# Two transformer layers of a long kernel: the last gate tile goes ahead of the compressed turn, and the scaled residual is made later and in three pieces

### What is the reference?

```python
for l in range(DEPTH):
    proj = h @ w_in[l]
    nq, nkv, ngate, gq, gk, gv, glr, gog, pu = jnp.split(proj, split_points, axis=-1)
    mixed = jnp.concatenate([
        nsa_mixer(nq, nkv, ngate, ...),          # 384 wide: compressed, selected and window attention
        gla_mixer(gq, gk, gv, glr, gog, ...),    # 384 wide: o * norm_g * silu(gog)
        pool_mixer(pu, pool_w[l], pool_scale[l]),# 256 wide
    ], axis=-1)
    h = layer_norm(DEEPNORM_ALPHA * h + mixed @ w_out[l], ln1_g[l], ln1_b[l])
    ff = jnp.square(jax.nn.relu(h @ w_up[l])) @ w_down[l]
    h = layer_norm(DEEPNORM_ALPHA * h + ff, ln2_g[l], ln2_b[l])
```

### What does the change do?

TensorE makes the tile `T_OG + 2` straight after `T_OG + 1`, in bank 7 in place of bank 0, ahead of both compressed turns, the transposes of the last pair and the pooling product; before, it came behind those four. Bank 7 holds attention scores until the last exponentials have read them, so TensorE waits for these first. ScalarE evacuates the tile ahead of `high_mix` of tiles 3 and 4, not behind that of 6 and 7. GpSimd, which scaled all eight residual tiles in one instruction as soon as the pooling product was done, now also waits until VectorE has all eight low parts of the mix, and scales in three instructions (two tiles, two tiles, four tiles). VectorE waits for the first piece before it adds the first output tile, for the third before it shifts all of `m_all`, and the semaphore counts four per layer.

```diff
--- before.py
+++ after.py
@@ -94,7 +94,7 @@
 IN1_ORDER = [T_LR, T_GK, T_GQ + 1, T_GQ, T_GV, T_GV + 1, T_GV + 2, T_KC, T_KS, T_VC, T_KW, T_Q, T_Q + 1, T_Q + 2, T_VS, T_VW,
              T_PU, T_PU + 1, T_OG, T_OG + 1, T_OG + 2]
 IN1_NTH = {t: j for j, t in enumerate(IN1_ORDER)}
-IN1_BANKS = [0, 1, 2, 3] + [1, 2, 0] * 4 + [1] + [0] * 4
+IN1_BANKS = [0, 1, 2, 3] + [1, 2, 0] * 4 + [1] + [0] * 3 + [7]
 IN1_ALONE = 4
 CMP_AFTER = 9
 OUT1_ORDER = [3, 4, 6, 7, 5, 0, 1, 2]
@@ -1302,12 +1302,13 @@
                 values(3)
                 turn(4)
                 one(T_OG + 1)
+                pe.wait_ge(attn_exp, base + 6)
+                one(T_OG + 2)
                 compressed_turn(0)
                 values(4)
                 compressed_turn(1)
                 turn(5)
                 pooled_out()
-                one(T_OG + 2)
                 compressed_out()
                 values(5)
 
@@ -1955,6 +1956,7 @@
                 copy_out(4)
                 copy_ptc(1)
                 copy_pt(5)
+                evac(T_OG + 2)
                 high_mix(lambda k: act.wait_ge(gla_mixed, 3 * l + k - 2), (3, 4))
                 act.wait_ge(pool_done, l + 1)
                 for g in range(4):
@@ -1963,7 +1965,6 @@
                                         scale=pcol(f"pool_scale{l}", g // 2, r)), pool_mixed)
                 tell.settle()
                 high_mix(lambda k: None, (6, 7))
-                evac(T_OG + 2)
                 give(10)
                 high_mix(lambda k: act.wait_ge(gla_mixed, 3 * l + k - 2), (5,))
                 copy_out(5)
@@ -2435,12 +2436,13 @@
                     g = first + t
                     if t == 2:
                         dve.wait_ge(shift_done, m + 1)
+                        dve.wait_ge(m_scaled, 4 * (m // 2) + 3)
                         tell.settle()
                         tell(dve.scalar_tensor_tensor(m_all[:, :, 0:S], over(bank(5, 0, S), KT), -float(KT), m_all[:, :, 0:S], ALU.mult, ALU.add),
                              shifted)
                         tell.settle()
                     dve.wait_ge(tile_done, g + 1)
-                    dve.wait_ge(m_scaled, m + 1)
+                    dve.wait_ge(m_scaled, 4 * (m // 2) + (4 if m % 2 else 1))
                     tell(dve.scalar_tensor_tensor(m_all[:, t, 0:S], bank(BANK[g], 0, S), 1.0 / W_SCALE, m_all[:, t, 0:S], ALU.mult, ALU.add),
                          *evac_value(g))
 
@@ -3244,8 +3246,10 @@
                 tell(pool.tensor_tensor(pool_d, pool_d, pool_u[:, :, 16:272], ALU.subtract), pooled)
 
                 pool.wait_ge(pool_done, l + 1)
-                tell.settle()
-                tell(pool.tensor_scalar(m_all[:, :, 0:S], h1, ALPHA, None, ALU.mult), m_scaled)
+                pool.wait_ge(x_ready, 8 * (3 * l + 1) + 8)
+                tell.settle()
+                for lo, hi in ((0, 2), (2, 4), (4, KT)):
+                    tell(pool.tensor_scalar(m_all[:, lo:hi, 0:S], h1[:, lo:hi, :], ALPHA, None, ALU.mult), m_scaled)
                 gather(f"out1_{l}", 2 * l)
                 layer_norm(2 * l, 1, l)
                 hidden_low(FT1 * l, FT1, f_relu, f_relu, 4, f1_hi, f1_lo, f_sq, S)
```

### What does the profiler show before the change?

How to read it: one execution, slowest core, us unless ns; L and a number is a source line. 1 busy time by engine, 2 the same in 40 slices (tenths; PEclk the granted TensorE clock), 3 DMA queues, 4 the chain that set the end, 5 groups by cost and what they waited for, 6 DMA issues and landing times.

```text
span 1395.5 us, 31671 instructions
## 1 busy us (share of the span) xinstructions
PE 1372.0 (98%) x13503; PEld 1174.4 (84%) x13503; DVE 1052.0 (75%) x1395; ACT 831.9 (60%) x1283; POOL 550.6 (39%) x449
## 2 busy tenths in 40 slices
PE   9999999999999999999999999999999999999997
PEld 7778888888778888888778888889888788888887
DVE  6897885557797884567887898756978765798853
ACT  5684554337675544446895756545776777575652
POOL 0144995122056991225210575603213211366610
PEclk9999999999999999999999999999999999999999
DMA  9543566554343666534336365552643333366551
GB/s 363 184 145 128 172 212 211 189 166 151 123 147 105 234 213 211 185 103 166 126 118 242 123 215 193 182 191 93 218 146 122 107 122 137 137 242 212 191 172 31
DMA packets 37020, 234.66 MB, mean 168 GB/s; under 512 B 4752, under 2 KB 7824, under 8 KB 10384
## 3 DMA queue, kind: packets, MB, share of 16 engines
q1 hardware_dynamic: 36880, 232.63, 48.7%
HBM read 231.57 MB, written 1.05 MB: 167 GB/s over the span
## 4 chain that ended last, share of the span: by engine, by line
PE 79%; DVE 11%; ACT 4%; issue 3%; POOL 1%; DMA 1%; SPq 0%; ACTq 0%; DVEq 0%; POOLq 0%
PE psum L733 22%; PE psum L734 22%; PE psum L735 22%; DVE low L2402 4%; ACT high L1733 2%; PE psum L818 1%; PE psum L819 1%; PE psum L820 1%; DMA raw<-stream 1%; PE psum L943 1%; PE psum L939 1%; POOL h L3215 1%; POOL m L3213 1%; DVE arena L2509 1%; ACT m L2135 0%
## 5 line engine op out<-in xcount | busy, mean ns | idle before, releaser
L2402 DVE SCALAR_TENSOR_TENSOR low<-raw,high 128x2048 f16<-128x2048 f32 (+5 forms) x247 | 532.4, 2162 | 188.2 <-ACT high L1733 187.6
L733 PE MATMUL psum<-u,high 128*128 128x256 f16 (+2 forms) x2008 | 552.7, 275 | 0.4 <-ACT arena L1719 0.3
L735 PE MATMUL psum<-u,low 128*128 128x256 f16 (+2 forms) x2008 | 552.4, 275 | 0.0
L734 PE MATMUL psum<-u,high 128*128 128x256 f16 (+2 forms) x2008 | 552.4, 275 | 0.0
L1733 ACT ACTIVATE high<-raw 128x2048 f16<-128x2048 f32 (+4 forms) x248 | 417.3, 1686 | 121.3 <-PE psum L735 88.6
L733 PE MATMUL psum<-arena,high 128*128 128x256 f16 (+2 forms) x1112 | 304.7, 274 | 1.3 <-DVE arena L2919 1.0
L735 PE MATMUL psum<-arena,low 128*128 128x256 f16 (+2 forms) x1112 | 304.7, 274 | 0.0
L734 PE MATMUL psum<-arena,high 128*128 128x256 f16 (+2 forms) x1112 | 304.7, 274 | 0.0
L733 PEld LDWEIGHTS psum<-u,high 128*128 128x128 f16 x2008 | 196.5, 98 | 33.4 <-issue 4.5
L734 PEld LDWEIGHTS psum<-u,high 128*128 128x128 f16 x2008 | 196.7, 98 | 29.0 <-issue 0.7
L735 PEld LDWEIGHTS psum<-u,low 128*128 128x128 f16 x2008 | 196.6, 98 | 28.1
(11 more groups left out here) (368 smaller groups left out, 1836.5 us busy)
## 6 DMA issues: line engine op xcount, KB each, us to landing
raw<-stream SPq DMA_DIRECT2D x206, 1024.0 KB, 4.8
raw<-stream SPq DMA_DIRECT2D x8, 768.0 KB, 4.2
raw<-stream SPq DMA_DIRECT2D x5, 512.0 KB, 3.6
raw<-stream SPq DMA_DIRECT2D x2, 896.0 KB, 4.5
con<-consts SPq DMA_DIRECT2D x1, 1437.0 KB, 12.2
h<-x_t SPq DMA_DIRECT2D x2, 512.0 KB, 6.0
raw<-stream SPq DMA_DIRECT2D x2, 448.0 KB, 5.5
misc<-small SPq DMA_DIRECT2D x1, 512.0 KB, 13.5
```

Of the source, the lines that this page charges most:

```text
L733: pe.matmul(out, w_hi, x[0], start=start, stop=False)
L734: pe.matmul(out, w_hi, x[1], start=False, stop=False)
L735: return pe.matmul(out, w_lo, x[0], start=False, stop=stop)
L2402: tell(dve.scalar_tensor_tensor(low[:, at:at + w], raw[:, off:off + w], W_SCALE, high[:, at:at + w], ALU.mult, ALU.subtract), split_ready ...
```

### How long did it take before?

| | before |
|---|---|
| median of 3 runs | 1397.73 us (1397.54 to 1397.87) |
| the profiled execution's own time | 1397.55 us |
| its span in the profile | 1395.5 us |
| PE busy | 1372.0 us, 98% |
| DVE busy | 1052.0 us, 75% |
| ACT busy | 831.9 us, 60% |
| POOL busy | 550.6 us, 39% |
| granted TensorE clock | 0.998 of full speed |

### Faster or slower?

Run time went up by 0.78%.

| | before | after |
|---|---|---|
| median | 1397.69 us (1397.43 to 1397.93, 6 runs) | 1409.36 us (1405.66 to 1412.28, 6 runs) |
| ratio, with 95% interval | | 1.0078 [1.0059, 1.0097] |
| profiled execution, its span | 1397.55, 1395.5 us | 1412.22, 1410.2 us |

The change makes the kernel slower by 11.7 us in the median. The six runs after lie in two groups: three at 1405.7 to 1406.8 us with a mean granted clock of 0.998 or 0.999, and three at 1411.9 to 1412.3 us with 0.994. The profiled one is of the second group.

What follows compares the result with a forecast made beforehand. TensorE was taken as the limit nearly everywhere, but fed just in time by ScalarE's chain at the output projection. Plus 1.5 us in each of two layers, 3.0 us in all, gave 1400.7 us, range 1397.6 to 1402.6.

Steps and rivals of the forecast that it cites:

- its smaller step: Ahead of the output projection: VectorE's low part of mix tile 0 comes late and TensorE waits, plus 1.5 us per layer.
- the late scaling costs nothing: Residual: GpSimd's three pieces end near 114, 115.3 and 118 us, before the addition and shift need them; given no cost.
- the mix chain: Output projection: ScalarE's copies start 1.9 us later, mix tile 0's low part about 1.6 us; plus 1.5 us per layer.
- two such terms, 3.0 us: Both layers: the mix chain's delay of 1.5 us in each makes the whole predicted cost, plus 3.0 us.
- The other side that the prediction named: Both layers: without GpSimd collisions TensorE keeps its 0.9 us in each, giving 1396.0 us; chance of faster 0.07.

### Why was the prediction wrong, though its smaller step was right in kind?

The main cause of the measured outcome: GpSimd's scaling of the residual was moved to a place where VectorE makes the low parts of weight slots, and these low parts held it up. The scaling took 9.09 us in place of 5.64. VectorE's shift of the residual (the instruction over all of `m_all` that subtracts a mean and needs all three pieces) started at 121.9 in place of 117.1 us, and the layer norm behind it, which TensorE needs, came late. With this part of the change alone each layer was 3.13 us longer and the kernel took 1403.70 us, against 1398.03 us for the kernel before beside it. With the whole change each layer was 4.31 us longer, 8.6 us in all; with the two low parts under the scaling cut short, the same kernel was only 0.94 us longer per layer and took 1399.24 us. In each of the five altered kernels the first layer grew by what this shift came late, within 0.03 us: 4.34 us late and 4.31 us longer with the whole change, 3.15 and 3.13 with the residual's part alone, 1.35 and 1.34 with the gate tile's move alone, 1.03 and 1.00 without GpSimd's wait, 0.96 and 0.94 with the low parts cut short.

**That the late scaling costs nothing: wrong, and this is the step that failed.** The prediction let GpSimd's three pieces end near 114, 115.3 and 118 us, ahead of the addition and the shift that use them. It took them in proportion from the 5.64 us of one instruction, as if VectorE's work beside them did not matter. They started when foreseen, at 112.7 us, but the last ended at 121.8 us. The rows tell why: VectorE's first low part runs from 112.5 to 114.8 us, its second from 116.9 to 119.2 us, and both kept their 2.28 us. The first piece, 1.51 us long when the low parts are cut short, took 3.40 us and ended 1.4 us behind the first low part; the last piece, 2.78 us long when they are cut short, took 4.26 us and ended 2.6 us behind the second one. The kernel before held the warning: there one of VectorE's four low parts of the mix, made while GpSimd scaled, took 3.86 us where the median of that line is 0.42 us. The source view of that line has it, first of before and then of after (count, then ns min/median/max):

```profile
L2428 DVE TENSOR_TENSOR arena<-arena x16: 409/415/3862, 102.6 to 412.4; 128x256 f16<-128x256 f32 x16
```

```profile
L2429 DVE TENSOR_TENSOR arena<-arena x16: 415/418/426, 105.1 to 424.0; 128x256 f16<-128x256 f32 x16
```

The prediction used the collision only as a gain to be had where it was, and did not ask what would run beside the scaling in its new place. The Trainium skill, "SBUF — State Buffer", section "Who interferes with whom", says that a VectorE instruction with two inputs in SBUF contends with a GpSimd instruction that reads SBUF, and that the one that is issued later blocks. The trace agrees on both orders: GpSimd first held a VectorE instruction for 3.4 us more than its own time before, and VectorE's low part, whose two inputs lie in SBUF, held GpSimd's pieces after. On the length of the hold, the rows show that an overlap of two records is not enough for a hold: before, VectorE was through with its four low parts at 107.46 us while the record of GpSimd's one instruction runs to 107.91 us. In all four kernels in which VectorE was held in the first layer (before, the gate tile's move alone, three pieces without the wait, low parts cut short), the hold ended 1.9 us ahead of the end of GpSimd's record, if the held instruction's usual time is taken off its end. And with three pieces right behind the pooling product, two low parts that lay within GpSimd's first two records (from 104.35 us on) took 0.43 and 0.42 us, their usual time.

**That the mix chain (ScalarE's copies, then VectorE's low parts of the attention tiles) moves later and TensorE waits for it: right in kind, too large in size.** The prediction put it at 1.5 us per layer, from 1.9 us of delay less 0.3 us of small waits and 0.1 us of slack. Without GpSimd's late start the changed kernel was 1.00 us longer per layer, and 1399.54 us in all. The gate tile does fill the 0.84 us of idling, and TensorE does give it back, as waits of 0.93 and 0.50 us inside the output projection. Two terms were off. The delay of ScalarE's copy behind the last transposes came to 1.6 us (103.24 against 101.19 us, less the 0.42 us that this execution was late already), not 1.9 us: in its new place the tile took 2.63 us, not 2.73, and the gap that it filled was 1.0 us beyond the usual distance of two matmul starts, not 0.84. And the chain behind that copy lost 0.65 us, not 0.3: the copy of the last values came 1.1 us late and the low parts of the attention tiles 1.0 us.

**That two such terms, 3.0 us, are the whole: wrong.** The parts of the change add up nearly: 1.00 to 1.34 us for the gate tile and 3.13 us for the residual, against 4.31 us together. Twice that is 8.6 us, which the three faster runs of the change show (1405.7 to 1406.8 us against 1397.7). The forecast range ended at 1402.6 us.

**The other side that the prediction named, that ScalarE and VectorE catch up once the collision is gone: came only in that 0.65 us.** The collision with the mix's low parts did go (in the changed kernel none of them takes over 0.43 us), but in the kernel before TensorE did not wait for them. In the new order, with the collision left in place, it cost 0.3 to 0.4 us per layer (1.34 us against 0.94 to 1.00 us).

**What was not foreseen: the clock.** The slower half of the changed kernel's runs, at 1411.9 to 1412.3 us, has a mean granted clock of 0.994 in place of 0.998 or 0.999. The profile of one shows 0.50, 1.2 GHz, for over 10 us in the second layer's attention, at a cost of 5.84 us. The median, 11.7 us above the kernel before, lies between the two halves: 8.6 us are the change's two layers, and the rest is that half of the runs lost some 6 us more. TensorE was recorded busy for 18.96 of the 19 us before the clock fell; it had gone from full tiles to narrow matmuls, as the kernel before also does in this place without a fall. With the gate tile's move alone the clock fell elsewhere, behind a wait of TensorE of 1.7 us, and eight of nine runs had a mean of 0.989 to 0.997. What sets the moment is open: the kernel before had runs with a lower mean clock as well (0.993 to 0.995, 1401.3 to 1402.2 us, 6 of 24), so the falls are not the change's alone, and no run isolated them.

### What carries over to other kernels?

When work is moved in time, cost it beside what runs in its new place, not by the duration in the old one. One VectorE instruction at nine times the median of its line was the mark of a shared resource here; look which of VectorE's instructions of that kind stand in the new place, and expect whichever engine comes second to wait. Do not read this off the overlap of the records alone, as GpSimd's record ran on 1.9 us after the hold had ended. And if a long GpSimd instruction must run beside short VectorE ones, splitting it cost 0.3 us here and cut the longest hold from 3.11 to 0.85 us.

### What did the runs show of the hardware?

- GpSimd's scaling and a VectorE instruction with two inputs in SBUF hold each other up, in both directions. VectorE's low part, where it came first, kept its own time of 2.28 us. A scaling of 128x1024 float32 on GpSimd took 2.78 us beside an almost empty VectorE and 4.26 us beside a low part of 2.28 us; a VectorE `tensor_tensor` of 128x256 took 3.86 us beside GpSimd's scaling, median 0.42 us. The hold on VectorE ended 1.9 us before GpSimd's record did, in four kernels.
- The granted clock fell to 0.50 for over 10 us in a stretch in which TensorE had been recorded busy (18.96 of the 19 us before). By their mean clock (0.994 against 0.998 or 0.999) three of six runs of the same kernel had such a fall and three had none.
